# Three query blocks in front of the last value block, and the values read after the memory tokens' high halves

**Trace summary.** The page is one execution under the profiler, slowest core; times in us unless marked ns, Lnnn a source line. Parts: engine busy times, 40 slices in busy tenths (PEclk is TensorE's granted clock), DMA queues, the critical chain, the costliest instruction groups (busy, mean ns, idle before and its releaser), DMA issues.

```text
span 321.6 us, 9418 instructions; the slowest of 8 cores (314.9 to 321.6 us)
## 1 busy us (share of the span) xinstructions
PE 304.6 (95%) x4042; PEld 269.2 (84%) x4042; DVE 207.7 (65%) x563; ACT 165.8 (52%) x314; POOL 9.5 (3%) x25
## 2 busy tenths in 40 slices
PE   8989999998999969999999999999999999999892
PEld 7869999997999859999999899779987777777660
DVE  6889796769999986633933241601486766676582
ACT  4797999559393755882542012121284444452464
POOL 1001000200005000000000010000000000000000
PEclk9999999999999997999999999999999999999998
DMA  7995033920215999999994999934999999999911
GB/s 165 305 313 188 3 74 71 321 68 2 68 65 169 324 303 167 314 321 340 336 312 145 349 305 339 338 126 142 328 317 340 330 343 320 331 314 337 382 58 33
DMA packets 25029, 75.64 MB, mean 235 GB/s; under 512 B 5096, under 2 KB 7288, under 8 KB 24604
## 3 DMA queue, kind: packets, MB, share of 16 engines
q1 hardware_dynamic: 24590, 73.86, 72.2%
q0 software_dynamic: 320, 1.05, 0.9%
q10 hardware_dynamic: 78, 0.13, 0.1%
HBM read 73.13 MB, written 0.87 MB: 230 GB/s over the span
## 4 chain that ended last, share of the span: by engine, by line
PE 74%; DMA 15%; ACT 3%; DVE 2%; issue 2%; SPq 1%; DVEq 0%
PE aux L801 10%; DMA w_raw<-in 9%; PE pj L801 9%; PE pj L645 7%; PE pj L651 7%; PE pj L647 6%; PE pj L646 6%; DMA v_after<-in 6%; PE pj L653 6%; PE pj L652 6%; PE aux L751 2%; PE aux L875 1%; PE aux L900 1%; PE aux L889 1%; SPq L531 1%
## 5 line engine op out<-in xcount | busy, mean ns | idle before, releaser
L645 PE MATMUL pj<-h_hi,w_hi 128*128 128x260 f32 x128 | 37.6, 294 | 1.3 <-DVE w_lo L1541 0.7
L647 PE MATMUL pj<-h_hi,w_lo 128*128 128x260 f32 x128 | 36.2, 282 | 0.0
L646 PE MATMUL pj<-h_lo,w_hi 128*128 128x260 f32 x128 | 36.1, 282 | 0.0
L1179 ACT ACTIVATE w_hi<-w_raw 128x1024 fp32r<-128x1024 f32 x25 | 26.4, 1055 | 16.6 <-PE pj L647 9.1
L645 PEld LDWEIGHTS pj<-h_hi,w_hi 128*128 128x128 f32 x128 | 24.1, 188 | 3.5 <-issue 1.7
L1536 DVE TENSOR_TENSOR w_lo<-w_raw,w_hi 128x1024 fp32r<-128x1024 f32 x20 | 24.4, 1218 | 1.1 <-ACT w_hi L1179 0.9
L646 PEld LDWEIGHTS pj<-h_lo,w_hi 128*128 128x128 f32 x128 | 24.1, 188 | 0.3 <-issue 0.2
L647 PEld LDWEIGHTS pj<-h_hi,w_lo 128*128 128x128 f32 x128 | 24.1, 188 | 0.0
L1443 ACT ACTIVATE mt_u<-mt_u 128x3 f32<-128x3 f32 x22 | 4.4, 202 | 27.6 <-DVE mt_u L1979 27.6
L651 PE MATMUL pj<-w_hi,h_hi 128*128 128x256 f32 x64 | 18.4, 288 | 0.0
L653 PE MATMUL pj<-w_hi,h_lo 128*128 128x256 f32 x64 | 18.0, 281 | 0.0
(11 more groups left out here) (411 smaller groups left out, 859.0 us busy)
## 6 DMA issues: line engine op xcount, KB each, us to landing
w_raw<-in SPq DMA_DIRECT2D x54, 512.0 KB, 10.0
h_under<-in SPq DMA_DIRECT2D x18, 512.0 KB, 12.4
x_under<-in SPq DMA_DIRECT2D x16, 512.0 KB, 10.6
spare<-in SPq DMA_DIRECT2D x8, 512.0 KB, 10.0
k_after<-in SPq DMA_DIRECT2D x8, 512.0 KB, 13.1
v_after<-in SPq DMA_DIRECT2D x8, 512.0 KB, 14.7
cmat<-in SPq DMA_DIRECT2D x5, 512.0 KB, 12.2
x<-in SPq DMA_DIRECT2D x4, 520.0 KB, 9.2
```

The lines of the kernel that those rows point to most:

```text
L645: pe.matmul(out, s_hi, m_hi_, start=first, stop=False)
L646: pe.matmul(out, s_hi, m_lo_, start=False, stop=False)
L647: ins = pe.matmul(out, s_lo, m_hi_, start=False, stop=last)
L1179: nc.scalar.activation(w_pair(n)[0], raw(n), ACT.Copy).then_inc(hi_done, 1)
```

**Starting point.**

| | before |
|---|---|
| median of 3 runs (lowest, highest) | 326.21 us (324.07, 327.24) |
| the profiled execution's own time | 323.52 us |
| its span on the slowest core (core 0) | 321.6 us |
| spans of the other cores, 1 to 7 | 314.9, 316.5, 319.3, 315.9, 318.8, 321.2, 316.4 us |
| busy: TensorE, VectorE, ScalarE | 95%, 65%, 52% |
| chain of waits: TensorE, DMA, ScalarE | 74%, 15%, 3% |
| TensorE busy from 113 to 119 us, core 0 and core 1 | 3.38 us, 5.52 us |
| TensorE's granted clock from 119 to 126 us, core 0 and core 1 | 0.76, 1.00 |
| last transfers in the chain of waits, core 0 | from 268.4 to 306.3 us |

**Computes.**

```python
h = _rmsnorm(x, lp['g_mix'])
q, k, v, u = jnp.split(h @ lp['w_in'], [SB_WIDTH, 2 * SB_WIDTH, 3 * SB_WIDTH], axis=-1)
...
def _mem_kv(mem, g_mem_kv, w_mk, w_mv):
    b = mem.shape[0]
    m = _rmsnorm(mem, g_mem_kv)
    mk = (m @ w_mk).reshape(b, MEM_TOKENS, MEM_HEADS, MEM_HEAD_DIM)
    mv = (m @ w_mv).reshape(b, MEM_TOKENS, MEM_HEADS, MEM_HEAD_DIM)
    return mk, mv
```

**Change tried.** TensorE multiplies query blocks 0 to 2 after the last chunk states and ahead of the last value block; query block 3 follows that value block. ScalarE, after the copy of `tail_parts`, waits for the last value block, makes the eight `m_hi` tiles, and then reads the second pair of value blocks out of PSUM (before, it read these first).

```diff
             chunk_states(2)
             value_block(N_V + 2)
             chunk_states(3)
+            for c in range(3):
+                queries(c)
             value_block(N_V + 3)
-
-            for c in range(AT):
-                queries(c)
+            queries(3)
             sum_tail()
             state_outputs()
             memory_keys(0)
@@
             act.wait_ge(vtail_done, 1)
             nc.scalar.activation(tail_parts, aux[:, 3, :], ACT.Copy).then_inc(tail_copied, 1)
-            read_values(1)
-
+
+            act.wait_ge(split_done, N_Q)
             act.wait_ge(mem_loaded, 16)
             for kt in range(KT):
                 nc.scalar.activation(m_hi[:, kt, :], memx[:, kt, :], ACT.Copy,
                                      scale=col("g_mem_kv", kt)).then_inc(m_hi_done, 1)
+            read_values(1)
             high(13)
             act.wait_ge(tail_summed, 1)
```

**Effect.** The edit cost 1.1% of the run time.

The changed kernel took 328.82 us in the median of 7 runs (328.33 to 330.04), the kernel before 326.11 us in 7 runs beside it (323.18 to 327.24). The ratio is 1.0109, with a 95% interval from 1.0068 to 1.0149: slower by about 1.1%.

The account below looks back on a forecast made before the run. TensorE was taken to set the pace: its own sum zero, the later adds hidden beneath the slowest core's hole, so the sum over the tokens moves -0.6 to +1 us. Forecast 326.6 us, range 322.5 to 331.

Parts of the forecast that it names:

- TensorE's own sum: TensorE around the moved query blocks: no matmul removed, no gap to fill, fourth query block still ends near 109.5 us; change zero.
- The high halves: High halves of the memory tokens: start at 108.4 instead of 106.79 us, end at 111.7, in time for VectorE at 111.6.
- the next weight transfer: Transfer needing the last value block's slot: issued 3.1 us later, so its high half starts at 113.7 to 114.6 us.
- the squares and the adds: Before the memory-token sum: ScalarE's square moves from 113.07 to about 116 us, VectorE's adds end at about 120.3 us.
- Cores without a hole: Cores without TensorE's unexplained wait: lose about 2 us, perhaps 1.7 us more by a lower clock, with 5 us in hand.
- The slowest core would gain or lose under 1 us: Sum over the memory tokens on the slowest core: between -0.6 and +1 us, gaining only 0.6 if the hole goes.
- VectorE's later adds: VectorE's adds over the memory tokens, 2.4 us: they fit beneath the slowest core's 2.56 us hole and cost nothing there.
- The way to a slower kernel that was named: Hole on top of later adds, later weight splits waiting too: slowest core loses 3 to 5 us, 330.5 us.
- The likeliest case: Time of the whole kernel: within 1% of the kernel before, chance 0.54.
- slower by over 1%: Time of the whole kernel: more than 1% above the kernel before, chance 0.24.

**Why the prediction was half right.**

The main cause of the slower kernel is that the three query blocks pause in their new place. On the cores of one die they took up to 7.4 us instead of 2.99, and on the slowest core the clock that fell after it cost the value block behind them 1.2 us more (7.65 us, against 6.43 us on unpaused cores and, with TensorE's order alone, on a paused core whose clock had stayed at 1.00); all that waits for this value block, down to the sum over the memory tokens, starts later. In the profile the slowest core ended 7.4 us after the fastest core, which had no pause (326.9 and 319.5 us). Three numbers show it. The ratio is the new kernel's time over that of the kernel before. With the same matmuls spread between the groups of the value block, the pauses were gone on one die and down to one or two per core on the other, and the ratio fell from 1.0109 to 1.0048 (intervals 1.0068 to 1.0149 and 1.0018 to 1.0079). With the squares and sums of the memory tokens put ahead of the weights that come late, but the pauses left, it stayed at 1.0117, and only the paused die was slow (a mean span of 324.4 against 319.4 us). With ScalarE's half of the change alone it was 0.9996. The pauses themselves are seen in the profiled run of each kernel; that they came in the others too is read from the spans of the two dies.

Point by point:

- TensorE's own sum would be zero, as the same matmuls only change places. This is the step that failed. The prediction priced the moved query blocks at their old duration, 3/4 of 4.15 us, read where they stood behind the value block. In the new place 96 matmuls, 31 ns apart on an unpaused core, run beside the load of the memory tokens and the gather of the pages, and on four cores they took 5.2 to 7.4 us. The traces of the kernel before had a hint that was passed over: a hole of 2.56 us in TensorE's work, at 116.11 us on its slowest core, for which the profile shows no wait either.
- The high halves would start with the end of the value block and still be in time; the next weight transfer would be issued 3.1 us later and push the squares and the adds to about 120.3 us. This came about as said on core 4 alone, without pauses: the high halves started at 108.66 us and the sum over the memory tokens at 120.3 us, where it had started at 117.5. On the other three unpaused cores the high halves started at 108.0 to 108.4 us and the sum at 118.5 to 119.7 us. On core 6 (118.5 us) the chain of waits to the sum ran through ScalarE's own work behind the value block and not through the transfer.
- Cores without a hole would lose about 2 us, perhaps 1.7 us more by the clock, and cores with one almost nothing. For the start of the sum this was about right: on cores 4 and 7, which had no hole, it moved by 2.8 and 1.7 us, on cores 5 and 6, with holes of 0.92 and 1.47 us, by 0.5 and -1.6 us. For the time of the kernel the size was too large. With the query blocks spread through the value block, which left one die without pauses but with the delay, its mean span was 1.4 us above that of the kernel before (320.7 against 319.3 us), and with the squares ahead of the late weights it was, on the unpaused die, level with it (319.4 against 319.3 us).
- The slowest core would gain or lose under 1 us, as VectorE's later adds fit beneath its hole of 2.56 us. That was the balance of one core. The slowest core of the changed kernel is another one, held up earlier and by more than the hole: its sum over the memory tokens starts at 124.65 us, 3.7 us after that of the slowest core before.
- The way to a slower kernel that was named, the hole on top of the later adds, and weights split later, gave 330.5 us. The kernel came out slower by a path that it did not name, pauses in the moved blocks themselves.
- The range from 322.5 to 331 us held the 328.8 us, which is luck as far as the path goes. The likeliest case, within 1%, was missed narrowly: the ratio is 1.0109, and slower by over 1% had 0.24.

What TensorE waits for in the pauses is open. With the load of the memory tokens and the gather of the pages put behind the three query blocks there were none in these on any of the 8 cores, and with half as many, slower matmuls none either. But dense matmuls beside busy transfers are not enough. Behind the value block, where the blocks stood before, the same four ran without a pause on all eight cores of the kernel before, at a DMA share of 0.82 to 1.02 (105.5 to 109.4 us); from 98.5 to 105 us, around the new place, it was 0.65 to 1.03. With ScalarE's half of the change alone two cores did pause once in the old place, for 0.35 us at most. Core 0 of the kernel before, columns: stretch in us, its length, busy us and records of TensorE, its weight loads, VectorE, ScalarE, GpSimd, then granted clock, DMA share, GB/s:

```profile
105.50:109.40 3.90, 3.84 (x128) 3.68 (x122) 3.80 (x14) 3.90 (x11) 0.00 (x0) 1.00 1.02 349
```

What differs is GpSimd, which issues the gather: there it was idle, beside the paused blocks of the slowest core it was busy for 4.20 us. Whether the gather, the load of the memory tokens or something else is to blame was not tried, nor why one die alone is hit. It was not tried either whether the taking of the profile plays a part: every time of the changed kernel comes with spans and clocks of its cores, so none shows it unobserved. That TensorE's instructions arrive too slowly would fit the short bursts; it is argued, not shown. The profile lists a queue for instructions that moved 32 packets and 0.52 MB, 16 KB a packet. The Trainium skill, "Runtime: NRT & Kernel Launch", section "Instruction fetch mechanics", says that each engine's instructions are streamed in blocks of 16 KiB by a DMA queue of its own, and that this is mostly hidden; by that section the packets are those blocks, and the trace agrees on their size. Their times in the trace did not settle it: on the slowest core one such packet moved within a quarter of a microsecond of 104.0, inside the last pause, but on a paused core of the kernel with the squares ahead of the late weights one moved between 106.25 and 106.50, after the pauses had ended at 105.60.

**What to carry to other kernels.**

A block of short matmuls has no fixed price: read what else runs in the place it is moved to, and compare all cores there, since one die can be hit and the other not. How busy the transfers are does not tell: at a DMA share as high the old place had no pauses. Work moved ahead of the last reader of a buffer delays everything that the buffer's release starts, here a weight transfer, so the gain must be looked for at the release and not at the engine that moved the work. If short matmuls must run beside heavy transfers, put them between groups of long ones: here that took the ratio from 1.0109 to 1.0048, though the original order, with the short block behind the long one, was still the best.

**What the runs showed of the hardware that was not expected.**

- The first 48 records of short matmuls (64 output rows, 68 columns) ran on every core at one pace, 1.47 us from the first to the 49th, and 96 of them took 2.99 us on an unpaused core, one every 31 ns. Twelve cores paused in the profiled runs of three kernels (the whole change, TensorE's order alone, the squares first). On ten of them the first pause came after 53 to 57 records, on two only after 77 and 82. Then the matmuls ran in bursts, mostly of 4 to 6, with 0.4 us of standstill between, a record every 0.15 us (0.75 us for 5). On six of the twelve cores one longer pause, of 1.1 us, ended it, and the remaining 22 to 26 records ran without a break.
- The pauses kept to one die: cores 0 to 3 in the profiled runs of the whole change and of TensorE's order alone; on another chip cores 4 to 7, with the squares first and, much shorter, with the query blocks spread through the value block. The other die did the same work in 2.99 us. Which die is hit, and why, was not tried.
- The pauses took the clock with them on most cores, but not on all. Busy for 4.31 of 7 us, TensorE of core 1 was granted 0.65 of its clock in the next 4 us, while core 6, busy throughout, was granted 1.00. With TensorE's order alone, core 3 was busy for 4.31 us of the same 7 us too and was granted 1.00 in the next 4 us; the value block then took 6.43 us, against 7.65 us on core 1 of the whole change.
